# Startup and first MLP tile of a hybrid DeltaNet block on eight cores: half of v's projection beside x's arrival, and a new order of the work around it

## The chip, the cores and the metric

The program runs on all 8 cores of one Trainium2 chip, two dies of four cores each. Each core computes the 128 tokens of the output that are its own, and for that the recurrent part of all tokens before them; no core talks to another. The metric is the device time of the slowest core, in microseconds (us). A core has TensorE (PE, with its weight loads shown as PEld), VectorE (DVE), ScalarE (ACT), GpSimd (POOL) and SyncE (SP), which here issues nearly all transfers. Each engine runs its own queue in order and waits on semaphores.

## The reference

One layer, `x` of 1024 tokens by 1024 channels, in float32:

```
h = rmsnorm(x); proj = h @ w_in           # q, k, v, z of 4 heads x 128; b, a per head; 512 pool channels
q, k, v = silu(causal_conv4(...)); q, k = l2norm
beta = sigmoid(b); g = -exp(a_log) * softplus(a + dt_bias)
o_a = chunked gated delta rule(q, k, v, g, beta); o_a = rmsnorm(o_a) * silu(z)
o_b = (mean over trailing windows 2/4/8/16 - token) @ pool_w, scaled
x = x + concat(o_a, o_b) @ w_out
up = causal_conv3(rmsnorm(x) @ w_up) + bias; gate, val = split(up)
x = x + (silu(gate) * val) @ w_down;  y = rmsnorm(x)
```

The delta rule needs, in each block of tokens, the inverse of a triangular matrix made of k's products, `beta` and the decays exp(G_i - G_j), with G the running sum of g.

## The kernel before

**Data.** x lies transposed, as 8 tiles of 128 channels by 1024 tokens. `w_in` comes as slabs of 128 output columns (512 KB each) through two buffers `stage`. Slabs of k and v, and q's of head 0, are split into a high and a low part (`slab_hi`, `slab_lo`, also two buffers each), as x is (`xw_hi`, `xw_lo`); a product is then three matmuls, high by high, low by high and high by low. For k and v a slab is two groups of 24 matmuls of 128x512 (the first and the second half of the tokens); q, z and pool slabs need only the last 146 tokens.

**Order of the slabs.** `SLABS` (L62): k0, q0, v0, k1, then v, q, k of the next head and so on. `GROUPS` numbers their halves, `PASS_END` says up to which group each stage works.

**Startup.** SP issues slab 0, x's tile 0, slab 1, the rest of x. For each tile k of x, ACT makes `xw_hi` (L686) and the square (L682), DVE makes `xw_lo` (L1030) and adds up the squares (L1021), and PE does the six matmuls of head 0's k (`first_products`, L1405), with products for b and a after tiles 3 and 7 (L1423). Then PE sums the squares over channels (L1447), ACT forms the root (`rstd_row`, L698 and L701), and PE works through the remaining groups with `dense(n, until)` (L1522, the matmuls are L1549): 33 matmuls (`BA_AT`), the turn of b and a (L1679), 51 more (`STARTUP_FIRST`), and then the steps of `PREP` with fillers `STARTUP_FILL` between them. DVE evacuates groups (`evacuate_to`, L1069), works out beta and g from b and a (tiles `sc`, `ba`, `g_tok`, `g_hi`, `g_lo`, L1085 to L1125) with taps of k's convolution (`conv_taps`, L409 and L412) in between, and then q's and v's taps. POOL makes the low part of the fourth slab (L517), the mask times beta (`masked_beta`, L542) and the right sides of the running sums (`right_sides`, L530 and L532).

**The steps of PREP**, for head 0 in the order of L79. `sumsq_k`: PE sums k's squares (L1560), ACT takes the logarithm (L748) and, once the decays are there, the exponentials with k's norm in the bias (L741). `decay`: PE forms the differences of running sums (L1584, L1585). `decay_win`: the same for the last tokens, and the other half of the exponentials. `kk`: PE forms k's products (L1602), POOL multiplies the decays by the masked beta (`decays`, L551), DVE makes `lmat` of both (L1164 to L1169). `sumsq_q`: q's norm. Then POOL makes diagonal blocks compact (L584), DVE scales columns for head 0 (`scale_columns`, behind a wait for ACT's `ex`, L829), forms the first step of the inverse (`x0`, L1199 to L1203), and PE starts `level1a` (L1453).

**Passes.** For each head h there is a pass over `STEPS`: six levels of the inversion (small matmuls with turns through DVE and ACT), the recurrent chain of head h-1, the preparation of head h+1 and, behind each step, matmuls of the next slabs as filler (`FILL`). POOL makes the right sides and masked beta of head h+1 at `level2a` of pass h.

**End.** After the last chain the outputs are normed (`norm_o`, L894 to L901), projected (L1663) and added to x (`x2`, L1348). The MLP has 22 tiles of 128 gate and 128 value channels. For tile g PE forms up (L1859; L1823 for the first, on input not yet scaled by the root), ACT does tap 0 (L944), DVE two taps for each (L1378), ACT the silu (L948), DVE the product (L1383) and its low part (L1386), ACT the high part (L952) and the high part of the down slab (`make_down_hi`, L933), POOL that slab's low part (L651), PE the down product (`down`, L1413 to L1415). Weights come through a ring of five slots (L455, L458). Tile 0's down slab is split after the residual's copy (`res`, L923); DVE makes the scaled input `h2` for tiles 1 to 21 in eight operations (L1360) before it touches tile 0.

## Time and profile before

| what | us |
|---|---|
| median of 3 runs | 398.27 (397.82 to 399.29) |
| the profiled execution, slowest core | 398.29 |
| its span, core 2 | 396.5 (cores 392.3 to 396.5) |
| PE busy | 360.1 (91%) |
| PEld busy | 311.0 (78%) |
| DVE, ACT, POOL busy | 242.7, 179.9, 155.0 |

All times of rows are counted from the span's start on core 2. A timeline row gives the start, the duration, engine and line, the operation with output <- inputs, the shape of output <- input, the count of instructions merged, and in brackets how long the engine had been idle before and who released it. Matmuls overlap in a row's durations: the distance from one start to the next is what one costs. Busy PE is not PE at its peak.

### The profile page before, as it was taken

How to read it: one execution, taken by the hardware profiler on the slowest of the kernel's cores; microseconds unless marked ns; L12 is line 12 of the kernel's file. 1: busy time of each engine (PE TensorE's matmuls, PEld its weight loads, DVE VectorE, ACT ScalarE, POOL GpSimd, SP SyncE). 2: the span in 40 equal slices, each digit the busy share in tenths (PEclk: the TensorE clock that was granted, in tenths of full speed). 3: DMA queues.
4: the chain of work that ended last, by engine and by line, in shares of the span. 5: the costliest groups of instructions: out<-in, count | busy, mean ns of one | idle time of the engine just before them, and what ended most of it. 6: DMA issues, size and time to landing. Idle time of an engine off the chain costs nothing.

```text
span 396.5 us, 9037 instructions; the slowest of 8 cores (392.3 to 396.5 us)
## 1 busy us (share of the span) xinstructions
PE 360.1 (91%) x3666; PEld 311.0 (78%) x3666; DVE 242.7 (61%) x556; ACT 179.9 (45%) x357; POOL 155.0 (39%) x184
## 2 busy tenths in 40 slices
PE   0889997889999999899999989999799999999992
PEld 0646886668888687687988879899699999999991
DVE  7899897694956948858475653325733333333333
ACT  2874248126446254353533516403544444444443
POOL 8518357561602946700134210000444444444440
PEclk9999999898999989999899999999899999999998
DMA  7931100101910013000034111899979999889001
GB/s 227 319 139 56 53 2 1 55 2 25 340 64 2 2 48 114 0 2 4 2 107 142 72 57 55 238 331 357 288 269 291 323 320 339 309 311 319 26 0 53
DMA packets 13033, 56.13 MB, mean 142 GB/s; under 512 B 1728, under 2 KB 3008, under 8 KB 9920
## 3 DMA queue, kind: packets, MB, share of 16 engines
q1 hardware_dynamic: 12704, 55.40, 41.4%
q8 instruction: 29, 0.48, 0.5%
q10 hardware_dynamic: 288, 0.16, 0.3%
q14 instruction: 12, 0.10, 0.1%
HBM read 55.03 MB, written 0.52 MB: 140 GB/s over the span
## 4 chain that ended last, share of the span: by engine, by line
PE 69%; DVE 11%; DMA 6%; ACT 5%; issue 5%; POOL 3%; SPq 0%; DVEq 0%; POOLq 0%
PE ps L1549 21%; PE ps L1859 18%; PE ps L1453 3%; PE ps L1413 3%; DMA big<-in_w_out 3%; DVE rstd_row L1021 3%; PE ps L1415 3%; PE ps L1414 3%; PE ps L1663 3%; DMA big<-in_xT 2%; PE ps L1560 2%; PE ps L1623 1%; PE ps L1602 1%; PE ps L1633 1%; PE ps L1512 1%
## 5 line engine op out<-in xcount | busy, mean ns | idle before, releaser
L651 POOL TENSOR_TENSOR slab_lo<-ring,slab_hi 128x1024 fp32r<-128x1024 f32 x22 | 51.9, 2358 | 100.8 <-ACT slab_hi L933 100.8
L1859 PEld LDWEIGHTS ps<-kv,ring 128*128 128x128 f32 x672 | 78.6, 191 | 1.9
L1859 PE MATMUL ps<-kv,ring 128*128 128x130 f32 x672 | 78.7, 275 | 0.0
L1378 DVE SCALAR_TENSOR_TENSOR raw<-ps,cols,raw 128x128 f32<-128x128 f32 x84 | 29.4, 351 | 52.9 <-ACT raw L944 51.4
L1549 PE MATMUL ps<-xw_hi,slab_hi 128*128 128x512 f32 (+1 forms) x120 | 49.8, 415 | 0.0
L1549 PE MATMUL ps<-xw_hi,slab_lo 128*128 128x512 f32 (+1 forms) x120 | 48.1, 401 | 0.0
L1549 PE MATMUL ps<-xw_lo,slab_hi 128*128 128x512 f32 (+1 forms) x120 | 48.0, 400 | 0.0
L412 DVE SCALAR_TENSOR_TENSOR kv<-raw,cols,kv 128x1023 f32<-128x1023 f32 (+2 forms) x24 | 34.5, 1438 | 0.3
L944 ACT ACTIVATE raw<-ps,cols 128x128 f32<-128x128 f32 x42 | 19.1, 457 | 33.7 <-PE ps L1859 33.7
L551 POOL TENSOR_TENSOR gam<-gam,beta_m 128x256 f32<-128x256 f32 x16 | 11.2, 733 | 53.9 <-ACT gam L741 53.9
L1549 PE MATMUL ps<-xwn,stage 128*128 128x146 f32 x176 | 29.1, 313 | 0.4 <-DMA stage<-in_w_in 0.4
L517 POOL TENSOR_TENSOR slab_lo<-stage,slab_hi 128x256 fp32r<-128x256 f32 x24 | 19.1, 828 | 23.1 <-ACT slab_hi L667 22.8
L1549 PEld LDWEIGHTS ps<-xw_hi,slab_hi 128*128 128x128 f32 x120 | 23.7, 197 | 4.5 <-issue 0.2
L1549 PEld LDWEIGHTS ps<-xw_lo,slab_hi 128*128 128x128 f32 x120 | 23.2, 193 | 4.7
L1549 PEld LDWEIGHTS ps<-xwn,stage 128*128 128x128 f32 x176 | 26.1, 209 | 0.9 <-issue 0.6
L1549 PEld LDWEIGHTS ps<-xw_hi,slab_lo 128*128 128x128 f32 x120 | 23.3, 194 | 4.4 <-issue 0.2
L839 ACT ACTIVATE t<-ps 128x128 f32<-128x128 f32 (+1 forms) x24 | 7.1, 296 | 38.6 <-PE ps L1453 23.4
L1413 PE MATMUL ps<-slab_hi,rwin_hi 128*128 128x512 f32 x44 | 19.8, 450 | 3.5 <-issue 2.5
L933 ACT ACTIVATE slab_hi<-ring 128x1024 fp32r<-128x1024 f32 x22 | 22.9, 1040 | 0.0
L1414 PE MATMUL ps<-slab_hi,rwin_lo 128*128 128x512 f32 x44 | 17.9, 406 | 0.0
L1415 PE MATMUL ps<-slab_lo,rwin_hi 128*128 128x512 f32 x44 | 17.9, 406 | 0.0
L1663 PE MATMUL ps<-cat,big 128*128 128x130 f32 x128 | 17.3, 277 | 0.2 <-DMA big<-in_w_out 0.2
(308 smaller groups left out, 730.6 us busy)
## 6 DMA issues: line engine op xcount, KB each, us to landing
ring<-in_w_up SPq DMA_DIRECT2D x22, 1024.0 KB, 7.1
ring<-in_w_down SPq DMA_DIRECT2D x22, 512.0 KB, 8.3
stage<-in_w_in SPq DMA_DIRECT2D x20, 512.0 KB, 3.3
big<-in_xT SPq DMA_DIRECT2D x8, 512.0 KB, 11.9
big<-in_w_out SPq DMA_DIRECT2D x1, 2560.0 KB, 11.3
big<-in_w_out SPq DMA_DIRECT2D x1, 1536.0 KB, 10.4
xwn<-in_xT SPq DMA_DIRECT2D x1, 520.0 KB, 4.8
inverse<-in_final_norm_w SPq DMA_DIRECT2D x1, 512.0 KB, 24.3
```

The source lines that it names most:

```text
L412: engine.scalar_tensor_tensor(y, src, w, y, ALU.mult, ALU.add).then_inc(done, 1)
L517: last = pool_.tensor_tensor(slab_lo[:, m % 2, c], stage[:, SPLIT_SLABS[m] % 2, c], slab_hi[:, m % 2, c].bitcast(F32), ALU.subtract)
L651: pool_.tensor_tensor(down_lo[:, g % 2, :], ring_down(g), down_hi[:, g % 2, :].bitcast(F32), ALU.subtract)\
L933: act.activation(down_hi[:, g % 2, :], ring_down(g), ACT.Copy).then_inc(S["down_hi_done"], 1)
L944: act.activation(up_c[:, g % 3, e, :], up[:, LEAD:WIN], ACT.Identity, scale=cols[:, c + 2:c + 3], bias=cols[:, COL_FFN_B + e * FT + g:][:, ...
L1378: dve.scalar_tensor_tensor(y, up[:, LEAD - tap:WIN - tap], cols[:, c + LEAD - tap:c + LEAD - tap + 1], y, ALU.mult, ALU.add)\
L1413: pe.matmul(out_, w_hi, a_hi, start=first, stop=False)
L1414: pe.matmul(out_, w_lo, a_hi, start=False, stop=False)
L1415: return pe.matmul(out_, w_hi, a_lo, start=False, stop=final)
L1549: last = pe.matmul(dst, w, a, start=(u == 0), stop=(u == UNITS[g] - 1))
L1663: last = pe.matmul(bank(b)[:, (m - first) * WIN:(m - first + 1) * WIN], wo[:, m, k, :], cat[:, k, :], start=(m == first and k == HEADS), s ...
L1859: last = pe.matmul(bank(up_bank(g, e))[:, 0:WIN], ring_up(g)[:, e, k, :], h2[:, k, :] if g else x2_w[k], start=(k == 0), stop=(k == KT - 1))
```

## The change

It has three parts. (1) `SLABS` starts k0, v0, q0, k1. While x comes in, PE also does the first half of head 0's v, one tile of x behind k (`first_values`, in bank 2); the last three matmuls stand behind the last products for b and a. POOL's `xwn` waits for DVE's last sum in place of ACT's last square. (2) In DVE's startup two of k's taps move ahead of `ba`, one stays among the operations for g, one moves behind `g_lo`; q's and v's taps follow in a row; `decay` goes ahead of `sumsq_k`; `x0` goes ahead of the wait for `ex` and the scaling; PE's numbers of filler matmuls and DVE's evacuations are set anew; one reciprocal moves from early to late; ACT's silu of q goes with that of v. POOL signals the decays by halves. The right sides and masked beta of head 1 are made at the start of pass 0, and those of head h+2 at `level6a` and `level6c` of pass h. (3) ACT splits down slabs 0 and 1 ahead of the evacuation of the last head's output, tap 0 of tile 0's gate goes ahead of the residual's copy, and DVE treats tile 0's gate first and makes `h2` in three operations from the already weighted input. `tap0` and `make_down_hi` are the old code as functions.

```diff
@@ -59,7 +59,7 @@
-SLABS = [("k", 0), ("q", 0), ("v", 0), ("k", 1)]
+SLABS = [("k", 0), ("v", 0), ("q", 0), ("k", 1)]
@@ -76,7 +76,7 @@
-PREP = ("sumsq_k", "decay", "decay_win", "kk", "sumsq_q")
+PREP_START = ("decay", "sumsq_k", "decay_win", "kk", "sumsq_q")
@@ -524,6 +524,7 @@
+                    pool_.wait_ge(S["decay_win_mm"], h)
@@ -537,7 +538,7 @@
-                    pool_.wait_ge(S["gamb_done"], h)
+                    pool_.wait_ge(S["gamb_done"], 2 * h)
@@ -549,7 +550,8 @@
-                last.then_inc(S["gamb_done"], 1)
+                    if n % 2:
+                        last.then_inc(S["gamb_done"], 1)
@@ -586,7 +588,7 @@
-            pool_.wait_ge(S["sq_x"], KT)
+            pool_.wait_ge(S["ssum_step"], KT - 1)
@@ -634,9 +636,13 @@
-                        if step == "level2a":
-                            right_sides(h + 1)
-                            masked_beta(h + 1)
+                        if step == "level1a" and not h:
+                            right_sides(1)
+                            masked_beta(1)
+                        elif step == "level6a" and h + 2 < HEADS:
+                            right_sides(h + 2)
+                        elif step == "level6c" and h + 2 < HEADS:
+                            masked_beta(h + 2)
@@ -817,12 +823,12 @@
-            silu_q(0)
...
-            for step in PREP:
+            for step in PREP_START:
...
+                    silu_q(0)
@@ -882,7 +888,7 @@
-                    elif step in PREP and h + 1 < HEADS:
+                    elif step in PREP_START and h + 1 < HEADS:
@@ -903,7 +909,29 @@
+            def tap0(g, e):
+                up = bank(up_bank(g, e)) if g else up_first[:, e, :]
+                act.wait_ge(*((S["up_mm"], 2 * g + e + 1) if g else (S["normed2"], e + 2)))
+                if g >= 3:
+                    act.wait_ge(S["act_done"], g - 2)
+                c = COL_FFN_W + (e * FT + g) * FFN_CONV
+                act.activation(up_c[:, g % 3, e, :], up[:, LEAD:WIN], ACT.Identity,
+                               scale=cols[:, c + 2:c + 3], bias=cols[:, COL_FFN_B + e * FT + g:][:, 0:1])\
+                    .then_inc(S["tap0"], 1)
+
+            def make_down_hi(g):
+                act.wait_ge(down_in[g % RING], 16 * (g // RING + 1))
+                if g >= 2:
+
+                    act.wait_ge(S["down_mm"], g - 1)
+                else:
+
+                    act.wait_ge(S["dense_done"], NG)
+                act.activation(down_hi[:, g % 2, :], ring_down(g), ACT.Copy).then_inc(S["down_hi_done"], 1)
+
...
+            for g in range(2):
+                make_down_hi(g)
@@ -919,38 +947,20 @@
+            tap0(0, 0)
...
-            def make_down_hi(g):
-                act.wait_ge(down_in[g % RING], 16 * (g // RING + 1))
-                if g >= 2:
-
-                    act.wait_ge(S["down_mm"], g - 1)
-                else:
-
-                    act.wait_ge(S["dense_done"], NG)
-                act.activation(down_hi[:, g % 2, :], ring_down(g), ACT.Copy).then_inc(S["down_hi_done"], 1)
-
-
-            make_down_hi(0)
...
-                for e in range(2):
-                    up = bank(up_bank(g, e)) if g else up_first[:, e, :]
-                    act.wait_ge(*((S["up_mm"], 2 * g + e + 1) if g else (S["normed2"], e + 2)))
-                    if g >= 3:
-                        act.wait_ge(S["act_done"], g - 2)
-                    c = COL_FFN_W + (e * FT + g) * FFN_CONV
-                    act.activation(up_c[:, g % 3, e, :], up[:, LEAD:WIN], ACT.Identity,
-                                   scale=cols[:, c + 2:c + 3], bias=cols[:, COL_FFN_B + e * FT + g:][:, 0:1])\
-                        .then_inc(S["tap0"], 1)
+                for e in range(2) if g else (1,):
+                    tap0(g, e)
...
-                if g + 1 < FT:
+                if 0 < g < FT - 1:
@@ -1073,23 +1083,21 @@
-            for gp in range(2):
-                dve.reciprocal(inv_cnt[:, gp, :], inv_cnt[:, gp, :]).then_inc(S["cnt_done"], 1)
+            dve.reciprocal(inv_cnt[:, 0, :], inv_cnt[:, 0, :]).then_inc(S["cnt_done"], 1)
...
-            evacuate_to(1)
+            evacuate_to(2)
+            conv_taps(dve, 0, "kk", taken)
...
-            evacuate_to(2)
...
-            conv_taps(dve, 0, "k", taken)
@@ -1106,8 +1114,6 @@
-            evacuate_to(3)
-            conv_taps(dve, 0, "k", taken)
@@ -1115,7 +1121,6 @@
-            conv_taps(dve, 0, "k", taken)
@@ -1124,7 +1129,7 @@
-            conv_taps(dve, 0, "qqqq", taken)
+            conv_taps(dve, 0, "k", taken)
@@ -1132,7 +1137,8 @@
-            conv_taps(dve, 0, "vvv", taken)
+            conv_taps(dve, 0, "qqqqvvv", taken)
+
@@ -1154,7 +1160,7 @@
-                    dve.wait_ge(S["gamb_done"], h + 1)
+                    dve.wait_ge(S["gamb_done"], 2 * h + 1)
@@ -1163,27 +1169,13 @@
+                    dve.wait_ge(S["gamb_done"], 2 * h + 2)
...
-
-            for step in PREP:
-                prep(0, step)
-                if step == "sumsq_q":
-                    dve.wait_ge(S["ex_done"], 1)
-                    dve.wait_ge(S["beta_tabs"], 2 + HEADS)
-                    dve.tensor_tensor(beg[:, :, :], beta_in[:, :, :], ex[:, 0, :, :], ALU.mult).then_inc(S["sc_dve"], 1)
-                    dve.wait_ge(S["sc_dve"], 15)
-                    scale_columns(0)
-                evacuate_to(STARTUP_EVAC[step])
-                if step == "decay":
-                    conv_taps(dve, 0, "v", taken)
-                elif step == "decay_win":
-                    for gp in range(2, PG):
-                        dve.reciprocal(inv_cnt[:, gp, :], inv_cnt[:, gp, :]).then_inc(S["cnt_done"], 1)
@@ -1264,8 +1256,21 @@
+            for step in PREP_START:
+                prep(0, step)
+                evacuate_to(STARTUP_EVAC[step])
+                if step == "decay":
+                    conv_taps(dve, 0, "v", taken)
+                elif step == "decay_win":
+                    for gp in range(1, PG):
+                        dve.reciprocal(inv_cnt[:, gp, :], inv_cnt[:, gp, :]).then_inc(S["cnt_done"], 1)
...
+            dve.wait_ge(S["ex_done"], 1)
+            dve.wait_ge(S["beta_tabs"], 2 + HEADS)
+            dve.tensor_tensor(beg[:, :, :], beta_in[:, :, :], ex[:, 0, :, :], ALU.mult).then_inc(S["sc_dve"], 1)
+            dve.wait_ge(S["sc_dve"], 15)
+            scale_columns(0)
@@ -1323,7 +1328,7 @@
-                    elif step in PREP and h + 1 < HEADS:
+                    elif step in PREP_START and h + 1 < HEADS:
@@ -1356,12 +1361,13 @@
-            for k in range(KT):
-                dve.scalar_tensor_tensor(h2[:, k, :], x2[:, k, :], cols[:, COL_NORM2 + k:COL_NORM2 + k + 1], rstd2[:, :],
-                                         ALU.mult, ALU.mult).then_inc(S["h2_done"], 1)
-
-
...
+                if e:
+                    for lo, hi in ((0, 4), (4, KT - 1)):
+                        dve.tensor_tensor(h2[:, lo:hi, :], beta_m[:, lo * WIN:hi * WIN].rearrange("p (k t) -> p k t", t=WIN),
+                                          rstd2.unsqueeze(1).to_broadcast([P, hi - lo, WIN]), ALU.mult)\
+                           .then_inc(S["h2_done"], 1)
+                    dve.tensor_tensor(h2[:, KT - 1, :], x2_w[KT - 1], rstd2[:, :], ALU.mult).then_inc(S["h2_done"], 1)
@@ -1409,6 +1415,12 @@
+            def first_values(k):
+                last = split_product(bank(2), slab_hi[:, 1, blk(k)], slab_lo[:, 1, blk(k)],
+                                     xw_hi[:, k, halfc(0)], xw_lo[:, k, halfc(0)], k == 0, k == KT - 1)
+                if k == KT - 1:
+                    last.then_inc(S["dense_done"], 1)
+
@@ -1438,8 +1450,11 @@
+                    pe.wait_ge(S["slab_lo_done"], 2)
+                    first_values(k - 1)
...
+            first_values(KT - 1)
@@ -1517,7 +1532,7 @@
-            at = [INDEX["k", 0, 1] + 1, 0]
+            at = [INDEX["v", 0, 0] + 1, 0]
@@ -1680,7 +1695,7 @@
-            for step in PREP:
+            for step in PREP_START:
@@ -1784,7 +1799,7 @@
-                    elif step in PREP and h + 1 < HEADS:
+                    elif step in PREP_START and h + 1 < HEADS:
@@ -1855,7 +1870,7 @@
-                            pe.wait_ge(S["h2_done"], KT + k + 1)
+                            pe.wait_ge(S["h2_done"], KT + (1 if k < 4 else 2 if k < KT - 1 else 3))
@@ -1891,10 +1906,10 @@
-BA_AT, STARTUP_FIRST = 33, 51
-
-STARTUP_FILL = {"sumsq_k": 14, "decay": 6, "decay_win": 4, "kk": 6, "sumsq_q": 0}
-STARTUP_EVAC = {"sumsq_k": FIRST + 1, "decay": FIRST + 2, "decay_win": FIRST + 2, "kk": FIRST + 2, "sumsq_q": FIRST + 2}
+BA_AT, STARTUP_FIRST = 24, 50
+
+STARTUP_FILL = {"decay": 3, "sumsq_k": 4, "decay_win": 2, "kk": 6, "sumsq_q": 0}
+STARTUP_EVAC = {"decay": FIRST + 1, "sumsq_k": FIRST + 2, "decay_win": FIRST + 2, "kk": FIRST + 2, "sumsq_q": FIRST + 2}
...
```

## Rows read from the trace of the kernel before

**Rows 1.** Timeline of PE, 17 to 39 us: start, duration, line, tiles, idle before and releaser.

```profile
17.02 0.63 PE L1413 MATMUL ps<-xw_hi,slab_hi 128*128 128x512 f32 x1
...
28.51 0.40 PE L1415 MATMUL ps<-xw_lo,slab_hi 128*128 128x512 f32 x1
...
28.75 0.39 PE L1413 MATMUL ps<-xw_hi,slab_hi 128*128 128x512 f32 x1
...
29.54 1.92 PE L1423 MATMUL ps<-big,lmat 128*32 128x512 f32 x16
...
32.16 1.98 PE L1447 MATMUL ps<-rstd_row,ones_r 128*128 128x512 f32 x4 [0.69 <-DVE rstd_row L1021]
...
33.58 0.63 PE L1549 MATMUL ps<-xw_hi,slab_hi 128*128 128x146 f32 x1
...
38.76 1.85 PE L1679 MATMUL ps<-add_parts,wT 128*128 128x8 f32 x16
```

**Rows 2.** Timeline of ACT, 35 to 62 us.

```profile
35.39 1.06 ACT L701 ACTIVATE rstd_row<-rstd_row 128x1024 f32<-128x1024 f32 x1
...
59.36 2.18 ACT L741 ACTIVATE gam<-ps,k_ln 128x128 f32<-128x128 f32 x8 [4.04 <-PE ps L1585]
```

**Rows 3.** Timeline of DVE, 40 to 70 us.

```profile
40.64 0.23 DVE L1085 COPY ba<-ps 128x64 f32<-128x64 f32 x1 [1.74 <-PE ps L1679]
...
45.66 1.91 DVE L412 SCALAR_TENSOR_TENSOR kv<-raw,cols,kv 128x1022 f32<-128x1022 f32 x1
...
48.04 1.27 DVE L412 SCALAR_TENSOR_TENSOR kv<-raw,cols,kv 128x1021 f32<-128x1021 f32 x1
...
49.67 0.19 DVE L1125 TENSOR_TENSOR g_lo<-g_tok,g_hi 128x32 f32<-128x32 f32 x1
...
60.47 1.78 DVE L1186 RECIPROCAL inv_cnt<-inv_cnt 128x130 f32<-128x130 f32 x2
...
63.48 0.69 DVE L1164 TENSOR_TENSOR lmat<-ps,gam 128x512 f32<-128x512 f32 x1 [1.24 <-POOL gam L551]
...
69.14 0.28 DVE L1199 TENSOR_TENSOR small<-small,m_level_c 128x128 f32<-128x128 f32 x1
```

**Rows 4.** Timeline of POOL, 44 to 67 us.

```profile
44.40 2.08 POOL L542 TENSOR_TENSOR beta_m<-beta,m_strict 128x512 f32<-128x512 f32 x2 [3.00 <-DVE sc L1104]
...
54.67 0.61 POOL L532 TENSOR_TENSOR rwin_lo<-g_lo,tri 128x256 fp32r<-128x256 f32 x1
...
65.67 1.33 POOL L584 COPY small<-lmat 32x128 f32<-32x128 f32 x4 [1.53 <-DVE lmat L1169]
```

**Rows 5.** Timeline of PE, 52 to 72 us.

```profile
52.49 1.84 PE L1560 MATMUL ps<-ones_r,k_d 128*128 128x1 f32 x16
...
58.14 0.48 PE L1584 MATMUL ps<-right_hi,tri 128*128 128x512 f32 x1
...
71.01 0.45 PE L1453 MATMUL ps<-small 32*32 32x32 f32 x32 [3.84 <-DVE small L1189]
```

**Rows 6.** Timeline of PE, 284 to 291 us, where the MLP's first tiles run.

```profile
284.36 0.76 PE L1413 MATMUL ps<-slab_hi,rwin_hi 128*128 128x512 f32 x1 [2.50 <-issue]
...
287.06 2.11 PE L1859 MATMUL ps<-kv,ring 128*128 128x130 f32 x16
```

**Rows 7.** Timeline of ACT, 265 to 281 us.

```profile
265.84 0.28 ACT L773 ACTIVATE o_all<-ps 128x130 f32<-128x130 f32 x1 [11.98 <-PE ps L1631]
...
277.69 1.02 ACT L923 ACTIVATE wT<-ps 128x1024 f32<-128x1024 f32 x1
...
279.55 0.87 ACT L944 ACTIVATE raw<-raw,cols 128x128 f32<-128x128 f32 x2
```

**Rows 8.** Timeline of DVE, 280 to 284 us.

```profile
280.07 3.20 DVE L1378 SCALAR_TENSOR_TENSOR raw<-raw,cols 128x128 f32<-128x128 f32 x4 [0.86 <-ACT raw L944]
```

**Rows 9.** Line L458, the second of its transfers: issue, and time to landing.

```profile
L458 SPq DMA_DIRECT2D ring<-in_w_down x1: 523/523/523, 249.8 to 249.8; - x1
...
DMA to landing us min/median/max: 16.8/16.8/16.8
```

## The prediction

> **What bounds the kernel now.** I read the page first: TensorE (PE) is busy 360.1 of a span of 396.5 us, so only its pauses, its stretches at the low clock, and work put into its pauses can move the end. The waits of PE and then the timelines of all engines, from the start and around the MLP's first tiles, give three places that the change touches. (a) While x comes in, PE does six long matmuls for each tile of x, at 0.234 each (28.51 to 28.75 [rows 1]), so 1.4 us of work, and then waits for VectorE (DVE); it starts the sums of squares at 32.16, after a wait of 0.69 for DVE's last addition. (b) PE stands idle 3.84 before the first inversion step at 71.01 [rows 5]: no filler is left and a chain over PE, DVE, ScalarE (ACT) and GpSimd (POOL) ends last; its last part is DVE's `x0`, which starts at 69.14 [rows 3] and stands in the code behind a wait for ACT's `ex`. (c) PE stands idle 2.50 before the first down product at 284.36, and the six matmuls of that product take until 287.06 [rows 6], 2.70 in place of 6 x 0.234 = 1.40: the low one of the clock's two levels (1.2 in place of 2.4 GHz) after the pause. Everywhere else PE has work, so a shift there moves the end only through PE's own queue.
>
> **Half of v while x comes in.** 24 long matmuls (5.6 us) move ahead of the sums. PE stands at 17.02 at the end of x's tile 1 [rows 1]. From there it has three of v's at the low clock's 0.43 (18.2, the clock having risen by 17.8), six tiles of 9 x 0.234 = 2.1 (12.6), two blocks for b and a of 1.9 (row of 29.54), and v's last three (0.7): the sums start at 35.2, 3.0 later than 32.16. DVE's pace covers only the pauses that PE had; from tile 3 on PE is now the slower of the two. POOL's `xwn`, put behind the last sum, then lies beside nothing that PE waits for; I cost it at nothing, and DVE's last additions, which it stretched before, end ahead of 35.2 either way. So of 5.6 us moved, 3.0 are paid at once, and the root of the mean square, done at 36.45 before [rows 2], comes at 39.5.
>
> **The decays' chain, up to POOL's right sides.** PE: sums 1.4 (32.16 to 33.58), v's second half 5.6, then the turn of b and a at 42.2, which takes 1.9 (38.76 to 40.64 [rows 1, 3]): `ba` at 44.1, where it was 40.64. DVE's own work behind the root (the product of `ba_T`, two evacuations, two taps; 0.7 for 512 columns and 1.27 for a tap [rows 3], some 1.2 for the product) ends at about 44 and is hidden. From `ba` to the end of `g_lo` it took 9.2 (40.64 to 49.86 [rows 3]). Taken out of that stretch are one long tap of 1.91 and one of 1.27 [rows 3], the first tap (0.7) and two evacuations (0.9); that leaves 4.5. But POOL's low part of k's slab and the masked beta (2.08 [rows 4]) now lie beside this row of small operations, and next to the masked beta a tap took 1.91 where a free one took 1.27 [rows 3]. That is +0.6 for each meeting, and I take two: 5.8, so `g_lo` ends at 49.9, as before (49.86). The bounds are 48.6 (no meeting) and 51.8 (five). The right sides end 5.4 behind it (49.86 to 55.28 [rows 4]), at 55.3. PE gets there first: its 50 matmuls of filler end between 53 (q's 24 are short) and 55.8 (all at 0.234). It stands about 2 us idle; that is the price of filler consumed early, and it costs only what the chain costs.
>
> **Decays before k's squares.** The decays' matmuls start at 55.3, where they were at 58.14 [rows 5]. Behind them come four matmuls (0.9), three of filler (0.7) and the 16 small ones for k's norms, 1.84 [rows 5]: the norms are there at 58.9, two short ACT operations follow, and the exponentials start at 59.4. They started at 59.36 [rows 2]. The new order therefore wins nothing at this place: ACT needs both, and the norms are last now.
>
> **DVE's backlog, and x0 ahead of `ex`.** Behind `g_lo` DVE now holds what was taken out of the row: k's last tap (1.3), three evacuations (1.5), six small operations for the beta tables (some 0.25 each, 1.4), q's four short taps (0.3 to 0.6 each, 1.8), v's four (4.6), k's next evacuation (0.7), three reciprocals in place of two (two took 1.78 [rows 3], so 2.7), and one meeting with POOL (0.6). 49.9 + 14.6 = 64.5 to the first product of `lmat`, which came at 63.48, after a wait of 1.24 for POOL [rows 3]; handing POOL's product over by halves is hidden behind this. The first product is 1.0 later, but the second and third don't wait, and the hand-over to POOL's compaction (1.33, from 65.67 [rows 4]) is 0.8 to 1.0 later, so it ends at 67.9. Before, `x0` waited for `ex` and the scaling of columns, until 69.14 [rows 3], though the compaction was done at 67.0. Now it follows the compaction at once; from it to PE's first inversion step are 1.87 (69.14 to 71.01). So that step is at 69.75 in place of 71.01: **1.3 us earlier**. Bounds: +0.7 later (chain at its slow bound) and 3.2 earlier (chain at its fast bound, and the clock's low stretch behind the shorter pause gone). The scaling of columns (2 us) moves behind x0 and beside PE's transposes of k; if it isn't hidden, up to 0.7 is lost there.
>
> **POOL's factors moved.** 8 us of POOL work for a later head go from levels 2 and 3 of a pass to levels 5 and 6 of the pass before (head 1's to the start of pass 0). Each DVE operation with both inputs in SBUF that it meets loses some 0.6 [rows 3]. It leaves one place and comes to another, in front of DVE's corner of the inverse. I take 0, with -1.5 to +1.5.
> The Trainium skill's page "SBUF — State Buffer" (section "SBUF: two separate sides") says of the pair of ports that GpSimd and VectorE share that it is an exclusive lock, held for a whole instruction, also against a VectorE operation with two SBUF inputs. The row of 1.91 agrees. By the rule at its strictest each small operation of the decays' row could wait out a POOL instruction, which is rival 1 below.
>
> **The MLP's first tile.** Before, ACT copies the residual (277.69), splits the down slab, and only then does tap 0 (279.55 [rows 7]); DVE's four taps then take 3.20 [rows 8], beside POOL's low part of the same slab, which reads SBUF as they do. After: splits and low parts of two slabs are made long ahead; taps of 0.45, residual 0.95, 0.45 end at 279.5, then come two taps, product, high and low part, five operations of about 0.3 (a small one is 0.28 [rows 3, 7]) with their hand-overs, some 1.8: 281.3. PE's up products of tile 1 end at 281.86 (284.36 - 2.50 [rows 6]). So no pause and no low clock: 287.06 comes at 281.86 + 1.40 = 283.3, **gain 3.8**; DVE's eight products in three are hidden with it. Low bound: 1.3 (if the chain is 2.5 late after all), high bound 3.8.
> The two splits sit in ACT's queue ahead of the evacuation of the last head's output, which ran at 265.84 [rows 7]. The second waits for its slab: issued 249.85, landed 16.8 later [rows 9], at 266.65; with 1.04 for the split, ACT is free at 267.7, **1.9 late**. PE's norm sums wait for it, and the filler behind them hides 0.2: loss 1.7. The bounds are 0 (a landing 2 us earlier) and 4.
>
> **Sum.** 1.3 + 0 + 3.8 - 1.7 = 3.4 us. The profiled execution took 398.29 (span 396.5 and 1.8 around it), which is the median of the runs, 398.27. 398.3 - 3.4 = **394.9**.
>
> **Rivals.**
> 1. The decays' row is held by the lock: DVE's small operations meet POOL at every step, `g_lo` ends at 51.8 or later, and x0 with it 1.9 later. For it: the tap of 1.91. Against it: `g_lo` itself took 0.19. The first step loses its gain: 394.9 + 1.9 = 396.8.
> 2. The MLP's chain isn't done when PE is: ACT's three operations at 277.69 to 279.5 stay the limit and the gain there is 1.3, not 3.8. 394.9 + 2.5 = 397.4. For it: PE's pause was named "issue", so the releaser isn't sure. Against it: all of the chain's rows sum to 281.3.
> 3. ACT's wait on the second down slab becomes the bound of the last chain. It is queued in front of the evacuation, the norm, the output projection and x2. What speaks for it: 16.8 us from issue to landing, with the queue full. The change is slower than before once the wait costs more than 1.3 + 3.8 = 5.1, which is a landing after 270. Half as long again as in the row (25.2) lands at 275.0, costs 10.0, and gives 398.3 - 5.1 + 10.0 = 403.2.
> 4. Startup pays as by its fast bound and the wait on the slab is nil: 398.3 - 3.2 - 3.8 = 391.3.
>
> **How the numbers follow.** Forecast 0.58, rival 1 0.14, rival 2 0.10, rival 3 0.09, rival 4 0.09. 0.5% is about what a measurement of this kernel tells from no change: 2 us, so faster is below 396.3. The forecast's own range is 393.2 to 396.6, of which 0.05 lies above 396.3; a third of rival 1 and a quarter of rival 2 end below it. Faster: 0.53 + 0.09 + 0.05 + 0.02 = 0.69, and slower (above 400.3) is most of rival 3, 0.08; the rest, 0.23, is the same. The range that leaves 2 in 10 out reaches over both rivals on the one side and half way to rival 4 on the other: 392.2 to 397.8.
>
> **What would show it.** Sums at about 35.2 and no pause of PE between x's tiles; a pause of about 2 us before the decays' matmuls; the exponentials at 59.4; x0 right behind POOL's compaction and the first inversion step at 69.7; no pause ahead of the first down product; ACT idle on a DMA ahead of the last evacuation, with PE's norm sums late by some 1.5. The prediction is wrong if the exponentials start more than 1 us away from 59.4, if the pause at the down product stays, or if ACT's wait is over 4.

## The result: 1.0% slower, and the profile after

The changed kernel is **slower by 1.0%**: over the executions of both on one chip the ratio is 1.0104, with a 95% interval of 1.0075 to 1.0133. That is some 4 us where 3.4 less were forecast, and outside the range given. Whatever the kernel, in some executions the cores of a die get a lower clock and the time is some per cent longer (422.69 us in one of the changed kernel, with 0.89 granted on two cores); all ratios here leave these out. Its profiled execution took 401.31 us (span 399.6, core 3), the one of before 398.29.

Milestones, as means over the eight cores of one profiled execution each, since cores differ by 2 to 4 us among themselves:

| start of (us) | before | after | difference |
|---|---|---|---|
| the sums of squares (PE) | 32.5 | 36.1 | +3.6 |
| turn of b and a (PE) | 39.1 | 43.4 | +4.3 |
| `g_lo` (DVE) | 50.0 | 52.9 | +2.8 |
| decays (PE) | 58.5 | 59.3 | +0.8 |
| exponentials (ACT) | 59.7 | 65.1 | +5.4 |
| last `lmat` operation (DVE) | 65.3 | 71.9 | +6.7 |
| first inversion step (PE) | 71.4 | 77.3 | +5.9 |
| last pass's `u` product (PE) | 245.1 | 249.9 | +4.8 |
| first down product (PE) | 282.8 | 286.0 | +3.2 |
| output `y` (DVE) | 387.6 | 390.0 | +2.4 |

So the start loses 5.9, the passes give back 1.1 and the end 2.4. The rest between these 2.4 and the 4 us of the ratio lies in the slowest core, which is what counts: core 3 had the last `y` at 392.8.

Timeline of PE on core 3 of the kernel after, 19 to 79 us (start, duration, line, tiles, idle before and releaser), which answers [rows 1, 5]:

```profile
19.67 0.63 PE L1425 MATMUL ps<-xw_hi,slab_hi 128*128 128x512 f32 x1
20.09 0.45 PE L1426 MATMUL ps<-xw_hi,slab_lo 128*128 128x512 f32 x1
...
36.65 1.88 PE L1462 MATMUL ps<-rstd_row,ones_r 128*128 128x512 f32 x4
...
43.97 1.85 PE L1694 MATMUL ps<-add_parts,wT 128*128 128x8 f32 x16
...
59.92 0.51 PE L1599 MATMUL ps<-right_hi,tri 128*128 128x512 f32 x1 [2.90 <-POOL rwin_lo L533]
...
61.21 0.63 PE L1564 MATMUL ps<-xw_hi,slab_hi 128*128 128x512 f32 x1
61.63 0.63 PE L1564 MATMUL ps<-xw_hi,slab_lo 128*128 128x512 f32 x1
62.06 3.41 PE L1575 MATMUL ps<-ones_r,k_d 128*128 128x1 f32 x16
...
70.25 2.57 PE L1617 MATMUL ps<-kv 128*128 128x128 f32 x16
...
78.96 0.65 PE L1468 MATMUL ps<-small 32*32 32x32 f32 x32 [2.89 <-DVE small L1181]
```

Read it from the top: a long matmul still costs 0.43 (19.67 to 20.09) and from 20.38 on 0.234, so the clock rose at 20.1 here. The sums have no idle time ahead of them any more, on any core: PE is the bound of this stage. Then come 2.90 of idle before the decays (the same on all eight cores), and behind it PE is at the low level (0.42 from 61.21 to 61.63). k's norms take 3.41 where [rows 5] has 1.84. So it is on cores 0 and 3; on the other six the decays' own matmuls already run at 0.43 and the norms take 1.8 to 2.1. From decays to exponentials all eight need 5.6 to 6.2.

The same stretch in the view by windows, after (core 3) and before (core 2); the columns are length, busy time and instructions of PE, PEld, DVE, ACT and POOL, then the granted clock, the DMA share and GB/s:

```profile
34.00:60.00 26.00, 22.62 (x115) 16.96 (x114) 22.03 (x47) 9.23 (x12) 15.44 (x25) 0.93 0.12 41
60.00:80.00 20.00, 17.11 (x104) 14.75 (x105) 14.56 (x21) 9.64 (x22) 8.90 (x15) 0.70 0.03 6
```

```profile
34.00:60.00 26.00, 26.00 (x145) 22.29 (x144) 23.74 (x53) 10.46 (x18) 13.77 (x25) 1.00 0.12 41
60.00:80.00 20.00, 15.37 (x166) 12.02 (x164) 13.40 (x28) 9.65 (x19) 13.14 (x21) 0.91 0.07 27
```

Before, PE has no free time from 34 to 60 and then runs at 0.91. After, 3.4 are free there and from 60 to 80 the granted clock is 0.70 (0.70 to 0.77 over the cores, 0.83 to 0.91 before). DVE and POOL are far from full there in both (14.56 and 8.90 of 20 after, 13.40 and 13.14 before).

Timeline of DVE on core 3 after, which answers [rows 3]:

```profile
45.85 0.23 DVE L1095 COPY ba<-ps 128x64 f32<-128x64 f32 x1 [0.46 <-PE ps L1694]
46.11 0.51 DVE L1099 TENSOR_TENSOR sc<-ba,decay_par 128x32 f32<-128x32 f32 x1
46.66 0.64 DVE L1102 TENSOR_SCALAR sc<-sc 128x32 f32<-128x32 f32 x1
47.34 0.67 DVE L1104 TENSOR_TENSOR sc<-sc 128x32 f32<-128x32 f32 x1
47.93 1.80 DVE L412 SCALAR_TENSOR_TENSOR kv<-raw,cols,kv 128x1022 f32<-128x1022 f32 x1
...
51.53 0.98 DVE L1118 TENSOR_TENSOR sc<-sc 128x32 f32<-128x32 f32 x1
...
53.43 0.19 DVE L1130 TENSOR_TENSOR g_lo<-g_tok,g_hi 128x32 f32<-128x32 f32 x1
...
72.03 0.69 DVE L1170 TENSOR_TENSOR lmat<-ps,gam 128x512 f32<-128x512 f32 x1 [3.49 <-PE ps L1617]
...
75.77 0.85 DVE L1191 TENSOR_TENSOR small<-small,m_level_c 128x128 f32<-128x128 f32 x1 [1.50 <-POOL small L586]
```

and of POOL on the same core, which answers [rows 4]:

```profile
45.85 2.79 POOL L517 TENSOR_TENSOR slab_lo<-stage,slab_hi 128x256 fp32r<-128x256 f32 x4 [6.70 <-ACT slab_hi L673]
50.37 2.09 POOL L543 TENSOR_TENSOR beta_m<-beta,m_strict 128x512 f32<-128x512 f32 x2 [1.73 <-DVE sc L1112]
...
59.25 0.61 POOL L533 TENSOR_TENSOR rwin_lo<-g_lo,tri 128x256 fp32r<-128x256 f32 x1
...
75.74 2.92 POOL L517 TENSOR_TENSOR slab_lo<-stage,slab_hi 128x256 fp32r<-128x256 f32 x4
```

POOL's four pieces of the slab's low part take 0.70 each (2.79 / 4), and the three small operations of DVE beside them take 0.51, 0.64 and 0.67; alike ones without POOL take 0.17 to 0.19. DVE waits 3.49 for PE before the first product of `lmat` (1.9 to 3.5 over the cores): its backlog was done by then. x0 does start at once behind POOL's compaction, but beside the next slab's low part, and from its start to PE's step are 3.2 instead of 1.87.

The end, ACT on core 3 after, which answers [rows 7, 9]:

```profile
267.08 1.06 ACT L930 ACTIVATE slab_hi<-ring 128x1024 fp32r<-128x1024 f32 x1 [7.74 <-DMA ring<-in_w_down]
271.98 1.06 ACT L930 ACTIVATE slab_hi<-ring 128x1024 fp32r<-128x1024 f32 x1 [3.84 <-DMA ring<-in_w_down]
272.95 0.26 ACT L779 ACTIVATE o_all<-ps 128x130 f32<-128x130 f32 x1
```

and PE on the same core, which answers [rows 6]:

```profile
285.29 3.75 PE L1874 MATMUL ps<-kv,ring 128*128 128x130 f32 x32
288.79 0.48 PE L1425 MATMUL ps<-slab_hi,rwin_hi 128*128 128x512 f32 x1
...
290.29 1.95 PE L1874 MATMUL ps<-kv,ring 128*128 128x130 f32 x16
```

The pause ahead of the first down product is gone and the product takes 1.50 in place of 2.70. But the last head's output had to wait for the second down slab.

### The profile page after: what moved, and what is told of

Same layout as the page of the kernel before. It is cut to its first block, busy times and chain, and to the rows that moved or that the text cites. A ratio compares the mean times of both kernels' runs of the same rounds, so it can differ in the third digit from the quotient of the medians.

```text
span 399.6 us, 9039 instructions; the slowest of 8 cores (392.9 to 399.6 us)
## 1 busy us (share of the span) xinstructions
PE 365.8 (92%) x3666; PEld 316.0 (79%) x3666; DVE 243.5 (61%) x551; ACT 180.1 (45%) x357; POOL 152.8 (38%) x184
## 4 chain that ended last, share of the span: by engine, by line
PE 74%; DVE 10%; DMA 7%; issue 3%; POOL 2%; ACT 2%; SPq 1%; DVEq 0%; POOLq 0%
PE ps L1564 19%; PE ps L1874 19%; PE ps L1425 4%; DMA ring<-in_w_down 4%; PE ps L1426 4%; PE ps L1427 4%; PE ps L1468 3%; DMA big<-in_xT 2%; PE ps L1575 2%; PE ps L1617 2%; PE ps L1520 1%; PE ps L1527 1%; PE ps L1638 1%; PE ps L1648 1%; PE ps L1732 1%
## 5 line engine op out<-in xcount | busy, mean ns | idle before, releaser
L1564 PE MATMUL ps<-xw_hi,slab_hi 128*128 128x512 f32 (+1 forms) x112 | 47.7, 426 | 0.5 <-DVE q_raw L1079 0.5
L1564 PE MATMUL ps<-xw_lo,slab_hi 128*128 128x512 f32 (+1 forms) x112 | 46.0, 411 | 0.0
L1564 PE MATMUL ps<-xw_hi,slab_lo 128*128 128x512 f32 (+1 forms) x112 | 46.0, 411 | 0.0
L918 ACT ACTIVATE raw<-ps,cols 128x128 f32<-128x128 f32 x42 | 19.2, 457 | 34.3 <-PE ps L1874 34.3
L412 DVE SCALAR_TENSOR_TENSOR kv<-raw,cols,kv 128x1023 f32<-128x1023 f32 (+2 forms) x24 | 33.4, 1393 | 0.4
L1564 PE MATMUL ps<-xwn,stage 128*128 128x146 f32 x176 | 28.3, 306 | 0.3 <-DMA stage<-in_w_in 0.3
L1564 PEld LDWEIGHTS ps<-xw_hi,slab_hi 128*128 128x128 f32 x112 | 22.7, 203 | 5.0 <-DVE q_raw L1079 0.9
L1564 PEld LDWEIGHTS ps<-xw_lo,slab_hi 128*128 128x128 f32 x112 | 22.4, 200 | 4.3
## 6 DMA issues: line engine op xcount, KB each, us to landing
big<-in_w_out SPq DMA_DIRECT2D x1, 2560.0 KB, 15.7
```

Of the source, the lines that this page charges most:

```text
L412: engine.scalar_tensor_tensor(y, src, w, y, ALU.mult, ALU.add).then_inc(done, 1)
L918: act.activation(up_c[:, g % 3, e, :], up[:, LEAD:WIN], ACT.Identity, scale=cols[:, c + 2:c + 3], bias=cols[:, COL_FFN_B + e * FT + g:][:, ...
L1564: last = pe.matmul(dst, w, a, start=(u == 0), stop=(u == UNITS[g] - 1))
```

## The experiments

In this section "step 1" is PE's first inversion step, as a mean over the cores, and ratios are to the kernel before. Step 1 differs between executions of the same code, so it is worth counting it from the sums of squares. In the kernel before and in three runs with the same start (e1, e7, e10) that stretch is 38.9 each time. In the changed kernel it was 41.2, and in three runs with the same code from the sums on (e2, e4, e11) 42.2 to 42.7. A difference of 1 at step 1 against the changed kernel shows nothing by itself.

**The MLP's part by itself.** The kernel before, with the third part of the change alone.

> The kernel before with the third part of the change alone (splits of two down slabs ahead of the last evacuation, tap 0 ahead of the residual's copy, h2 in three operations). Theory: this part works, and all that was lost lies in the startup. From the end of the last head's inversion (first product with it, PE) to the first operation on y, before took 141.7 to 143.4 us on the eight cores and the changed kernel 139.0 to 141.4; so this kernel is 1 to 3 us faster than before, no pause of PE stands ahead of the first down product, and ACT waits for a DMA ahead of the last evacuation. Rival: ACT's wait gives all of it back on the slowest core: within 0.5 us of before.

Measured: 0.9983 (0.9955 to 1.0011). From the last evacuation to the first down product 15.8 in place of 18.5 on every core. From the last `u` product to that evacuation 19.2 on some cores, as before, and up to 22.2 on others; the slowest core, 0, has:

```profile
268.63 1.06 ACT L924 ACTIVATE slab_hi<-ring 128x1024 fp32r<-128x1024 f32 x1 [4.42 <-DMA ring<-in_w_down]
269.59 0.26 ACT L773 ACTIVATE o_all<-ps 128x130 f32<-128x130 f32 x1
```

The gain is there and ACT's wait for the slab takes it back just on the cores that set the time: the four longest spans (cores 0, 7, 5 and 3) have the four longest delays (2.2, 3.0, 2.3 and 2.6).

**Its complement.** The changed kernel without the MLP's part.

> The changed kernel with the third part undone. Theory that the loss is the startup's alone: slower than before by the 4 us measured plus the 2 that the MLP part had given back, so 5 to 7 us over before, with PE's pause of 2.5 ahead of the first down product back. Rival, that the MLP part is itself a loss: no slower than the changed kernel.

Measured: 1.0189 (1.0168 to 1.0211). The first two parts alone cost 1.9%, 7.5 us; the MLP's part is worth 0.8% in their company. Not all of that need be the MLP's: step 1 came at 78.5 in this execution, 1.2 later than in the changed kernel, in code that is the same up to there.

**The second down slab late.** The MLP's part again, with one call moved:

```diff
-            for g in range(2):
-                make_down_hi(g)
+            make_down_hi(0)
             evacuate_o(HEADS - 1)
...
+            make_down_hi(1)
             act.wait_ge(S["ssum2_mm"], 1)
```

> The kernel before with the third part of the change, but the second down slab split behind the squares of x2 instead of ahead of the last evacuation. Theory: in the kernel with the third part alone, ACT's wait for that slab held the last evacuation back by 0 to 2.9 us (from the last head's inversion to the evacuation 19.2 to 22.2 in place of 19.2 to 19.3). Here it is 19.3 on every core, the down product follows 15.8 behind the evacuation, and the kernel is 2.5 to 3.5 us faster than before. Rival: the wait only moves, as the slab's low part then meets DVE's work on x2 and the root: 1 us or less gained.

Measured: **0.9895** (0.9868 to 0.9922), 395.25 us: faster than both kernels, and 4.2 us faster than the one before, where 2.5 to 3.5 were expected. The evacuation follows the `u` product by 19.2 to 19.9 on all cores.

**PE kept busy before the decays.** The changed kernel with 12 extra long matmuls, whose result nothing reads, in the pause ahead of the decays.

```diff
             dense(STARTUP_FIRST, PASS_END[0])
+            pe.wait_ge(S["dense_evac"], FIRST)
+            for n in range(12):
+                pe.matmul(bank(3), slab_hi[:, 1, blk(n % KT)], xw_hi[:, n % KT, halfc(0)], start=True, stop=True)
```

> The changed kernel with 12 extra matmuls (their result is never read) on PE behind its 50 of filler, where it stood idle for 2.9 us ahead of the decays' matmuls. Theory of the clock: that pause brings the low level of TensorE's clock, and the decays, k's norms, the last tokens' decays and k's products all run at it; on core 3 the exponentials started 6.2 us after the decays' matmuls, and would at the high level start 4.2 after them. With the pause filled the exponentials come within 4.6 us of the decays' matmuls and the whole is 2 to 4 us faster than the changed kernel, though PE does 2.8 us more. Rival of the chain: the exponentials are late because k's norms now stand behind the decays and three matmuls of filler, whatever the clock; then 12 more matmuls bring nothing or cost up to 1.

Measured: 1.0071 (1.0043 to 1.0099). PE on its slowest core, 6:

```profile
57.95 2.97 PE L1700 MATMUL ps<-xw_hi,slab_hi 128*128 128x512 f32 x12
61.02 0.50 PE L1599 MATMUL ps<-right_hi,tri 128*128 128x512 f32 x1
...
62.76 1.84 PE L1575 MATMUL ps<-ones_r,k_d 128*128 128x1 f32 x16
```

The norms are back at 1.84 on every core, the exponentials come 4.2 behind the decays (5.8 after the change) and step 1 comes at 74.9 in place of 77.3, or 38.6 behind the sums in place of 41.2. So the low level behind the 2.9 of pause cost at least 2.4 at step 1. DVE no longer waits ahead of `lmat` here (0.1 at most on any core), so that something else now ends last; see the norms below. Only 0.3% is seen in the whole, 1.3 us where 2 to 4 were expected, and the intervals of the two kernels overlap.

**Extra matmuls ahead of x.** The changed kernel with 64 matmuls of 128 columns before the first product, their result not read.

> The changed kernel with 64 extra matmuls of 128 columns on constants before the first tile of x, when PE has nothing to do. Theory: the time at which the clock rises (20.1 on core 3, 17.6 in the profile of before) now costs time, as PE has become the slower side while x comes in: nine to fifteen of v's and k's matmuls ran at 0.43 in place of 0.234. With the clock up earlier the sums of squares start at 33.0 to 34.5 in place of 33.6 to 37.8 on the eight cores, and the kernel is 1 to 3 us faster than the changed one. Rival: the sums start as late as before, since DVE's tiles of x set the pace there or PE's pause ahead of x's second tile brings the low level back: no change.

Measured: 1.0163 (1.0139 to 1.0187). I had mis-sized it: they lasted until 15.7, where the first product otherwise starts at 10, and put the sums 2.1 later. It says nothing on what an earlier rise of the clock would bring, but the eight cores of the changed kernel do. By the distance of PE's matmuls the clock rose at 13.8 on core 7, where the sums start at 33.6, at 17.3 and 17.5 on cores 4 and 1 (35.2), and at 21.5 on core 0 (37.8). In the kernel before it rose between 15 and 20.4, and the sums started at 32.0 to 33.1 all the same, behind DVE.

**The norms first again.** The changed kernel with `sumsq_k` ahead of `decay`, as before:

```diff
-PREP_START = ("decay", "sumsq_k", "decay_win", "kk", "sumsq_q")
+PREP_START = ("sumsq_k", "decay", "decay_win", "kk", "sumsq_q")
-STARTUP_FILL = {"decay": 3, "sumsq_k": 4, "decay_win": 2, "kk": 6, "sumsq_q": 0}
+STARTUP_FILL = {"sumsq_k": 5, "decay": 5, "decay_win": 2, "kk": 4, "sumsq_q": 0}
```

> The changed kernel with k's norms ahead of the decays again, as before the change, and the filler behind the steps set anew (5, 5, 2, 4). Theory: putting the decays first was the wrong step. k's squares are ready at 57.0 on core 3 and PE stood idle from 57.0 to 59.9; the 16 small matmuls of the norms fit into that pause, which also keeps the clock up. The exponentials then start 1.2 us behind the decays' matmuls (they did in the kernel before) in place of 5.6 to 6.2, and the first inversion step comes at about 72 in place of 77.3 (mean of the cores): 4 to 5 us faster than the changed kernel, so a little faster than before. Rival: DVE's backlog (taps, evacuations, three reciprocals) sets the start of lmat once PE and ACT are early, as the prediction had it: then lmat starts 14.6 us behind g_lo, at about 67.5, and only 2 to 3 us are won.

Measured: 1.0012 (0.9986 to 1.0039). The exponentials come 1.2 to 2.1 behind the decays, step 1 at 75.2. ACT on core 4:

```profile
59.37 0.27 ACT L754 ACTIVATE k_ln<-ps,eps_b 128x8 f32<-128x8 f32 x1 [0.74 <-PE ps L1575]
59.67 0.21 ACT L757 ACTIVATE k_ln<-k_ln 128x8 f32<-128x8 f32 x1
63.73 2.17 ACT L747 ACTIVATE gam<-ps,k_ln 128x128 f32<-128x128 f32 x8 [3.85 <-PE ps L1600]
```

ACT has the norms 3.85 before PE has the decays, which come at 61.3 in place of 59.3 (the sums were 0.6 later in this execution). The new order costs 2.1 at step 1 and 0.9% of the whole, 3.7 us where 4 to 5 were expected. The clock did not stay up as I had thought (granted 0.77 to 0.91 from 60 to 80). What holds step 1 at 75.2 is the rival, DVE's backlog. DVE on core 3 has no wait ahead of `lmat`:

```profile
64.44 2.61 DVE L1266 RECIPROCAL inv_cnt<-inv_cnt 128x130 f32<-128x130 f32 x3
67.14 0.69 DVE L1170 TENSOR_TENSOR lmat<-ps,gam 128x512 f32<-128x512 f32 x1
```

That product starts 15.0 behind `g_lo` in the mean, and 14.9 to 15.4 in e3, e8 and e12, each time with 0.2 of wait at most; in the changed kernel it was 17.5. From the sums to step 1 are 38.6 (e3, e5, e8) and 38.8 (e12), as in the kernel before (38.9). So with this mended the rest of the loss at step 1 is the late start of the sums.

**Both mended.** Norms first and the second slab late in the changed kernel.

> The changed kernel with both mended: k's norms first, and the second down slab split behind the squares of x2. If both theories hold, what the two win adds up: 4 to 5 for the norms and about 1.5 for the slab over the changed kernel, so 1 to 3 us faster than the kernel before. Rival: what e5_norms_first wins is lost again in pass 0, where the moved right sides lie beside DVE's work: no faster than e7_mlp_slab_late.

Measured: 0.9975 (0.9947 to 1.0002). That is 1.0 us faster than before by the ratio, whose interval reaches no change; 1 to 3 were expected. It is below e5 by 0.4%, with intervals that overlap, and still behind e7, by about as much as step 1 (75.2 against 71.7) and the sums (36.6 against 32.8).

**v not beside x, first try.** The changed kernel with `first_values` removed and the slabs left as k, v, q.

> The changed kernel without the first half of v beside x: the 24 matmuls go back into the filler behind the sums (24, then 62, and 3, 8, 6, 8). Theory: these matmuls paid for 3.9 us of the root's delay (sums at 36.2 in place of 32.5, mean of the cores) and the row behind is a chain of waits, so PE's earlier work bought nothing. Then the sums are at 32.5 again, g_lo at about 49.5 in place of 52.9, the first inversion step 3 to 4 us earlier than in the changed kernel, and the kernel 3 to 4 us faster than it. Rival: PE's work is the bound up to the first inversion step, then the 5.6 us come back as filler and nothing is won.

Measured: 1.0208 (1.0161 to 1.0255), the opposite. The sums are back at 32.5, but `g_lo` comes at 54.5. ACT on core 5 shows a wait that I had made myself:

```profile
46.95 1.06 ACT L673 ACTIVATE slab_hi<-stage 128x1024 fp32r<-128x1024 f32 x1 [10.80 <-PE ps L1561]
47.92 0.21 ACT L712 ACTIVATE sc<-ba 128x32 f32<-128x32 f32 x1
```

The fourth slab's high part takes v's buffer, so its copy now waits until PE is done with v, and in ACT's queue the exponential of b and a stands behind it, with DVE's row behind that. In the changed kernel the half of v beside x also frees that buffer in time.

**v not beside x, without that wait.** The slabs again k, q, v, `first_values` removed, 33, 51 and then 9, 11, 4, 6 matmuls of filler.

> The changed kernel with the first part alone undone: slabs again k, q, v, none of v beside x, and the same number of filler matmuls placed as PE needs them (33 ahead of b and a, 51 behind, then 9, 11, 4, 6). In e6_v_not_beside_x the slabs were left as k, v, q, so that ScalarE's copy of the fourth slab waited for v with the exponential of b and a behind it; that can't happen here. My theory (half of v beside x is the root of the start's loss): sums at 32.5, g_lo near 48 to 50, decays near 56, exponentials 4.2 behind them at 60.5, first inversion step near 71.5 (before 71.4, changed 77.3), the whole 4 to 5 us faster than the changed kernel, ratio 0.999. Rival: VectorE's row of small operations and the norms behind the decays are what costs; then the sums come 3.6 earlier but the first inversion step no more than 2 us earlier, ratio 1.005 or above.

Measured: 1.0005 (0.9974 to 1.0035). Sums 32.5, `g_lo` 49.4, decays 55.9, exponentials 62.7, step 1 74.7. Each theory had part of it: the whole came out as by mine, step 1 only 2.6 earlier, near the rival's 2. What was left is the norms behind the decays: 6.7 from decays to exponentials, and 42.3 from the sums to step 1. PE on core 1:

```profile
56.26 0.50 PE L1596 MATMUL ps<-right_hi,tri 128*128 128x512 f32 x1 [2.94 <-POOL rwin_lo L533]
...
57.41 0.63 PE L1561 MATMUL ps<-xw_hi,slab_hi 128*128 128x512 f32 x1
...
60.95 1.84 PE L1572 MATMUL ps<-ones_r,k_d 128*128 128x1 f32 x16
```

The pause ahead of the decays is here too, and the nine matmuls of filler take 3.5 where 9 x 0.234 are 2.1. So of the 6.7, 1.4 is my own filler (9 in place of 3 matmuls) and up to 1.4 the low level, which six of the eight cores show.

**GpSimd's factors at their old place.**

> The changed kernel with GpSimd's right sides and masked beta back at step level2a. My term for this piece was 0 with -1.5 to +1.5. In the changed kernel the five right-side operations of head 1 run at 78.6 to 83.9 beside the scale columns of VectorE, which take 1.0 each instead of 0.2 to 0.6. Theory: undoing it gives the scale columns back some 1.5 us beside the inversion's first steps, the whole between 0 and 1 us faster than the changed kernel (ratio 1.008). Rival: the early move pays in the later heads; undone, 1 us or more slower than the changed kernel (ratio 1.013).

Measured: 1.0168 (1.0125 to 1.0210), slower than the changed kernel by 0.6%, as by the rival, though the intervals just overlap. From the first to the last `u` product are 130.3 in place of 129.2, so 1.1 of these 2.5 us. Another 1.0 is there at the last `lmat` operation already (72.9 in place of 71.9), ahead of what the edit changes, and is spread between executions.

**The factors' move alone**, on the kernel e10 below.

> e10_keep_ahead and, with it, GpSimd's right sides and masked beta of a later head at levels 1a, 6a and 6c and the decays handed over by halves. e11_factors_old showed that undoing them in the changed kernel cost 0.6%. Theory that the move pays by itself, in the passes (the stretch from the first to the last pass shorter): 1.5 to 2.5 us faster than e10, ratio 0.978. Rival: in e11 it was the late start with its low clock that made the old place costly; then no change against e10 (0.983).

Measured: 0.9862 (0.9835 to 0.9888), against e10's 0.9830: no gain (the intervals overlap). The passes are again 1.0 shorter (129.6 against 130.6), but step 1 comes at 72.9 in place of 71.6. DVE on core 3:

```profile
71.63 0.78 DVE L1203 TENSOR_TENSOR lhs_c<-small,m_own_c 128x128 f32<-128x128 f32 x1
72.33 1.12 DVE L1200 TENSOR_TENSOR small<-small,m_own_c 128x128 f32<-128x128 f32 x1
```

and POOL:

```profile
71.17 1.09 POOL L531 TENSOR_TENSOR right_hi<-g_hi,suf 128x512 fp32r<-128x512 f32 x1
72.22 1.08 POOL L531 TENSOR_TENSOR right_hi<-g_hi,tri 128x512 fp32r<-128x512 f32 x1
```

In e7 these two operations of DVE take 0.25 and 0.28. Head 1's right sides, now at the start of pass 0, stand beside the last operations of x0. So the move has two ends: later heads gain 1.0, head 1 loses 1.3 here and, from step 1 to the first `u` product, another 1.5. In the changed kernel that place was already taken by the slab's low part.

**x0 ahead of the scale columns, alone**, on e7.

> The kernel before with the MLP's new order and the second down slab late, as in e7_mlp_slab_late, and one piece of the start: x0 (the masks and transposes ahead of the first inversion step) goes ahead of beg and the scale columns. In e7 VectorE ends lmat at 66.7, idles 1.44 for ex, spends 2.1 on beg and the scale columns and starts x0 at 70.2, while TensorE idles 3.86 ahead of the first inversion step at 72.1. My theory: this piece pays when nothing ahead of it is late: the first inversion step 3.0 to 3.5 earlier, the whole 1.5 to 3 faster than e7, a ratio near 0.985 to the kernel before. Rival: the inversion soon meets another wait (the scaled right sides need beg), so that the first pass ends where it did and the ratio stays at 0.989.

Measured: 0.9902 (0.9872 to 0.9932), no change against e7's 0.9895. Step 1 comes 0.9 earlier (70.8), a third of what I expected; it isn't seen in the whole. x0 itself starts 2.3 earlier (67.6 in place of 69.8, means), but there POOL's low part of a slab stands beside it, and from its start to step 1 are 3.19 in place of 1.88. On core 3:

```profile
67.82 0.85 DVE L1197 TENSOR_TENSOR small<-small,m_level_c 128x128 f32<-128x128 f32 x1 [1.50 <-POOL small L584]
67.79 2.92 POOL L517 TENSOR_TENSOR slab_lo<-stage,slab_hi 128x256 fp32r<-128x256 f32 x4
```

**PE kept busy before the first inversion step**: e7 with 14 extra long matmuls, whose result nothing reads, in the pause there.

> e7_mlp_slab_late with 14 extra matmuls of 512 columns, whose result nothing reads, in the pause of TensorE ahead of the first inversion step. They take 14 x 0.23 = 3.3 us, within the pause of 3.86. Theory that the lowered clock behind the pause costs: 80:121 at 1.00 in every core and the whole 1 to 2 us faster than e7. Rival: steps of the inversion are bound by the exchanges between engines; no change against e7 (ratio 0.989), or slower by up to 0.5 where the extra matmuls overlap the step.

Measured: **0.9830** (0.9795 to 0.9866), 392.20 us, the fastest of all. PE on core 1:

```profile
68.14 3.44 PE L1703 MATMUL ps<-xw_hi,slab_hi 128*128 128x512 f32 x14
72.20 0.45 PE L1458 MATMUL ps<-small 32*32 32x32 f32 x32 [0.63 <-DVE small L1193]
72.59 1.09 PE L1725 MATMUL ps<-ident,kv 128*128 128x128 f32 x8
```

The view by windows for core 3, first e7, then this run (columns as above):

```profile
60.00:80.00 20.00, 16.14 (x158) 12.84 (x160) 13.38 (x28) 9.61 (x19) 11.86 (x19) 0.91 0.09 27
60.00:80.00 20.00, 18.99 (x191) 15.10 (x190) 14.93 (x31) 11.04 (x21) 11.83 (x18) 1.00 0.09 27
```

From 60 to 80 the granted clock is 1.00 on every core, where e7 has 0.83 to 0.91; from 80 to 121 it is 0.96 on cores 1 and 3 and 1.00 on six, not 1.00 on all as expected. Step 1 is where it was, but the filler behind it runs at 0.234 at once (0.43 in the kernel before, until 75.7), and the first `u` product comes 3.0 earlier than in e7 (112.5 against 115.4). 2.0 of it are left at the end of the span, and 0.65% (2.6 us) in the ratio, more than the 1 to 2 us expected.

**The same in the changed kernel mended**: e8 with 12 such matmuls.

> e8_norms_first_slab_late (the changed kernel with the norms' sums ahead of the decays and the second down slab late) with 12 extra matmuls, whose result nothing reads, ahead of the first inversion step. If the lowered clock is still what costs there, the whole is 1 to 2 us faster than e8 (ratio 0.994). If not, as e8 (0.9975), and what is left of the start's loss is the late sums and the longer row alone.

Measured: 1.0008 (0.9983 to 1.0034), no gain over e8's 0.9975. From step 1 to the first `u` product are 43.3 in place of 43.7. In e10 such matmuls brought 2.8 in that stretch, here 0.4. The clock behind step 1 is not the reason: the filler there runs at 0.234 here too, on every core. Part of it is GpSimd's moved factors, which are in this kernel and not in e10: e14, e10 with them, takes 42.3 for the stretch, 1.5 more than e10. The last 1.0 stays open; a difference that could make it, and that no run tested, is the scaling of columns, which stands behind x0 in this kernel.

## Why the prediction was wrong

It forecast -3.4 us and +4 came. Its own milestones, one by one:

1. **The sums, term mis-sized by 0.6 to 0.9.** Forecast 3.0 later, at 35.2 on core 2's times; measured 3.6 later in the mean, at 36.1 (33.6 to 37.8 over the cores). That PE becomes the bound of the stage was right, and no pause is seen between x's tiles from the second on. But I took the clock to have risen by 17.8, from one core of one execution; over the cores it rose between 13.8 and 21.5, and the sums follow it (33.6 to 37.8). With PE as the bound, each microsecond at the low level counts.
2. **The row to `g_lo`, mis-sized.** 5.8 was forecast with two meetings with POOL; it took 7.8 on core 3, the measure of the bound with five. The sum behind it (4.5) was right: the six operations beside POOL are 3.2 longer than alike ones alone, which leaves 4.6. `g_lo` ended at 53.6 there, not 49.9: 1.8 of it because `ba` came late (45.85 in place of 44.1), 2.0 in the row. The price of a meeting was about right (3.2 for six, 0.53 each, where 0.6 was taken). What was wrong is their number: I counted one for each of POOL's two jobs, but the low part of the slab is four instructions, which met four of DVE's, and the masked beta is two, which met two. The right sides took 6.2 (53.62 to 59.86) in place of 5.4, beside a tap that now stands next to their first product (2.02 in place of 1.04), and the decays came at 59.3 in place of 55.3. This is the point where rival 1 was right, and 0.14 too small a chance. The row is still shorter than before: from the turn of b and a to `g_lo` are 9.5 in the mean, 10.9 before.
   By the Trainium skill's page "SBUF — State Buffer" (section "SBUF: two separate sides") whichever of the two starts first holds the shared port pair for its whole instruction, and the other blocks until then. The operations of 0.51 to 0.67 beside pieces of 0.70 agree with that, as do the 0.78 and 1.12 of e14 beside 1.09 and 1.08: meetings are to be counted by POOL's instructions, and each costs up to the length of one.
3. **Decays before the norms, the step that failed outright.** I worked the order out as "wins nothing" with 4.1 from decays to exponentials. It lost: 5.8 in the trace (1.2 in the kernel before), against 1.2 to 2.1 with the norms first in e5. Two things were missed. The decays' own start moved later by step 2, so that norms behind them can't be free; with the decays bound by POOL, PE has idle time in front of them in which the norms cost nothing. And I noted that PE "stands about 2 us idle" and priced it at what the chain costs. e3 showed the other price: the low clock falls on the chain behind the pause, 2.4 at step 1. This 2.4 and the 2.1 of e5 are not to be added: either mend brings step 1 down to the same bound, DVE's backlog.
4. **DVE's backlog: rightly sized, but not the bound.** It was to set the start of `lmat`; DVE waited 3.49 for PE, 2.4 in the mean. Its size, 14.6 behind `g_lo`, was nearly right: in e3, e5, e8 and e12, where PE is in time, it is what ends last, at some 15.0. What the sum left out is POOL's next slab beside x0: x0 did follow the compaction at once, but met that `slab_lo`, 1.3 more. Alone this edit brought 0.9 at step 1 and nothing in the whole (e9). Step 1: forecast -1.3, measured +5.9. Counted from the sums, 3.6 of it are the sums' own delay by v beside x and 2.4 (in other executions up to 3.8) what lies between the sums and step 1. The norms first (e5, e8, e12) take off all of the second part. Undoing v beside x (e13) takes off all of the first, but its own filler and the low level gave 1.1 of it back, hence 2.6 at step 1.
5. **GpSimd's factors: 0 was within the bounds.** 1.0 gained in the passes (e11 and e14 agree), and in e14 given back at the start.
6. **The MLP: about right in size.** Forecast 3.8 at the first down product; measured 2.7 for the pause and 1.2 for the product. The wait on the slab, forecast at 1.9 late and 1.7 lost, was 1.0 on average and 1.7 on core 3. Its spread over the cores, 0 to 2.4, was what mattered: the slowest core sets the time, so that the loss counts nearly in full and rival 3 held in small.

Step 1 was forecast at 69.8, between 3.2 earlier and 0.7 later than before, and came at 77.3, outside these bounds. The 7.5 between forecast and measurement are, in means: 3.1 by which `g_lo` ended late (1 and 2), 0.2 by which DVE's backlog was longer than taken (14.8 behind the end of `g_lo`, 14.6 in the sum), 2.4 of DVE's wait for PE, which the sum put at nothing (3), and 1.7 from the first product of `lmat` to step 1, of which 1.3 is POOL beside x0 (4). All lie on one chain, and the MLP's 2.4 was too little to cover them.
